# Folding the channel transform of a Fourier mixing layer into the weights on either side of it

### Which function is being tuned?

```python
def fourier_mix(zf, w_fourier):
    B, S, _ = zf.shape
    f = zf.reshape(B, S, FOURIER_GROUPS, FOURIER_GROUP_DIM).astype(jnp.float32)
    f = jnp.fft.fft2(f, axes=(1, 3), norm="ortho").real.astype(zf.dtype)
    f = jnp.einsum('bsgc,gcd->bsgd', f, w_fourier)
    return f.reshape(B, S, FOURIER_WIDTH)
...
def token_mixer(h, w_in, w_fourier, sink, rel_bias):
    z = h @ w_in
    zf = z[..., :FOURIER_WIDTH]
    ...
    f = fourier_mix(zf, w_fourier)
    a = banded_attention(q, k, v, sink, rel_bias)
    return jnp.concatenate([f, a], axis=-1)
...
        h = rmsnorm(x, norm_mix[l])
        x = x + token_mixer(h, w_in[l], w_fourier[l], attn_sink[l], rel_bias) @ w_out[l]
        h = rmsnorm(x, norm_ffn[l])
        x = x + expert_choice_moe(h, w_router[l], w_gate[l], w_up[l], w_down[l])
```

### What does the change do?

The real input to the channel transform needs only 128 real spectrum columns for each group, cosines of 0 to 64 and sines of 1 to 63. These are multiplied into the first 512 columns of `w_in` at the start: each group is transposed, split and multiplied with the table (`turn_weights`, `fold_weights`), and the result split again. The chunk loop then makes the spectrum of each token tile as one row of groups (`spectrum`), and `channels` goes. Class 3 is no longer stored or multiplied: its results are the mirrored ones of class 1. The even classes take one position table per group, the cosine for two groups of columns and the sine for the other two, with a short extra product for the columns of frequency 64. `w_fourier`, unfolded by a constant matrix, is multiplied into the rows of `w_out` during stage two (`maps`, `mix`).

```diff
-            squares(0)
-            split_hi(act, 0)
-            act.wait_ge(ab_mm, 2)
-            act.activation(ab_hi[:, :].rearrange("p g c -> p (g c)"), ab_psum, ACT.Copy).then_inc(ab_hi_done, 1)
-            act.wait_ge(const_in, 80)
+            act.wait_ge(const_in, 48)
+            act.activation(real_hi[:, :], real[:, :], ACT.Copy).then_inc(wt_hi_done, 1)
+            weights_turned(0)
+            weights_turned(1)
+            square(0, 0)
+            square(0, 1)
+            weights_folded(0)
+            weights_turned(2)
+            square(0, 2)
+            square(0, 3)
+            weights_turned(3)
+            deviation(0)
+            for g in range(1, FG):
+                weights_folded(g)
             body(0, False)
...
             def half_turn(c, i):
+                dve.wait_ge(near_out, c * 2 + (i + 1))
+                dve.wait_ge(f_mm, c * CH + (2 * i + 2))
+                first, second = near[:, i], ps[:, SPECTRUM_BANK + 2 * i + 1]
+                u, v = turn_sb[:, 0:FW], turn_sb[:, FW:2 * FW]
+                (a_cos, a_sin, a_top), (b_cos, b_sin, b_top) = parts(first), parts(second)
+                if i == 0:
+                    turn(a_cos, b_cos, parts(u)[0], ALU.subtract)
+                    turn(a_sin, b_sin, parts(v)[1], ALU.subtract)
+                    turn(a_top, b_top, parts(u)[2], ALU.subtract)
+                else:
+                    turn(a_cos, b_cos, parts(v)[0], ALU.subtract)
+                    turn(b_sin, a_sin, parts(u)[1], ALU.subtract)
+                    turn(a_top, b_top, parts(v)[2], ALU.subtract)
+                turn(first, second, both[:, i], ALU.add)
...
+            def even_turns(c):
+
+                dve.wait_ge(turn_done, c * TURN_STEPS + 8)
+                a, b = (both[:, i].rearrange("p (g c) -> p g c", c=DH) for i in range(2))
+                for r, one in ((0, ALU.add), (2, ALU.subtract)):
+                    start = CLASS_COLS[r].start
+                    main = turn_sb[:, start:start + FW].rearrange("p (g c) -> p g c", c=DH)
+                    turn(a[:, :, 1:], b[:, :, 1:], main[:, :, 1:], one)
+                    turn(a[:, 0:FG, 0], b[:, 0:FG, 0], main[:, 0:FG, 0], one)
+                    turn(a[:, FG:, 0], b[:, FG:, 0], turn_sb[:, start + FW:start + FW + FG], one)
...
-            bias_rows.evacuate(dve, ps[:, bank_of(1)])
+            dve.wait_ge(wt_hi_done, 1)
+            dve.tensor_tensor(real_lo[:, :], real[:, :], real_hi[:, :].bitcast(F32), ALU.subtract).then_inc(wt_lo_done, 1)
+            weights_turned(0)
+            weights_turned(1)
+            weights_folded(0)
+            weights_turned(2)
+            weights_turned(3)
             normalise(0)
-            split_lo(dve, 0)
-            dve.wait_ge(ab_hi_done, 1)
-            dve.tensor_tensor(ab_lo[:, :].rearrange("p g c -> p (g c)"), ab_psum,
-                              ab_hi[:, :].rearrange("p g c -> p (g c)").bitcast(F32), ALU.subtract).then_inc(ab_lo_done, 1)
-            dve.wait_ge(const_in, 80)
+            for g in range(1, FG):
+                weights_folded(g)
+            bias_rows.evacuate(dve, ps[:, 3])
...
+            def turn_weights(g):
+                if g % 2 == 0:
+                    w_landed(pe, g // 2)
+                if g >= 2:
+                    pe.wait_ge(wt_lo_done, g)
+                for k in range(KT):
+                    last = pe.transpose(turned_bank(g)[:, k * P:(k + 1) * P], w_raw[:, g // 2, k, (g % 2) * P:(g % 2 + 1) * P], ident[:, :])
+                last.then_inc(wt_mm, 1)
+
+            def fold_weights(g):
+                pe.wait_ge(wt_lo_done, g + 2)
+                if g >= 2:
+                    pe.wait_ge(w_lo_done, g - 1)
+                for k in range(KT):
+                    rows = slice(k * P, (k + 1) * P)
+                    last = three_pass(pe, folded_bank(g)[:, rows], wt_hi[:, g % 2, rows], wt_lo[:, g % 2, rows], real_hi[:, :], real_lo[:, :], True, True)
+                last.then_inc(wf_mm, 1)
+
+            def spectrum(c, i):
+                if i == 0:
+                    pe.wait_ge(z_act, c * 3)
+                    pe.wait_ge(z_dve, c * 3)
+                    pe.wait_ge(w_lo_done, FG)
+                elif i == 3:
+                    pe.wait_ge(turn_done, c * TURN_STEPS)
+                tokens = slice(QORDER[i] * P, (QORDER[i] + 1) * P)
+                for k in range(KT):
+                    if i == 0:
+                        pe.wait_ge(lo_done, c * KT + (k + 1))
+                    last = three_pass(pe, ps[:, SPECTRUM_BANK + i], h_hi[:, k, tokens], h_lo[:, k, tokens], w_hi[:, k, 0:FW], w_lo[:, k, 0:FW],
+                                      k == 0, k == KT - 1)
+                last.then_inc(f_mm, 1)
...
-            def channels(c, i):
-
-                if i == 0:
-                    pe.wait_ge(zf_lo_done, c * NF + NF)
-                elif i == 2:
-                    pe.wait_ge(uv_act, c * 2 + 1)
-                elif i == 3:
-                    pe.wait_ge(uv_dve, c * 4 + 2)
-                tokens = slice(QORDER[i] * P, (QORDER[i] + 1) * P)
-                for g in range(FG):
-                    out = pair(i)[:, g * 2 * FD:(g + 1) * 2 * FD]
-                    last = three_pass(pe, out, zf_hi[:, g, tokens], zf_lo[:, g, tokens], ab_hi[:, g], ab_lo[:, g], True, True)
-                last.then_inc(uv_mm, 1)
-
-            bias_rows.product(pe, ps[:, bank_of(1)])
-            pe.wait_ge(const_in, 80)
-            for g in range(FG):
-                for t, table in enumerate((cc, cs)):
-                    last = pe.matmul(ab_psum[:, (2 * g + t) * FD:(2 * g + t + 1) * FD], table, wf[:, g], start=True, stop=True)
-            last.then_inc(ab_mm, 1)
+            pe.wait_ge(const_in, 48)
+            turn_weights(0)
+            turn_weights(1)
+            fold_weights(0)
+            turn_weights(2)
+            fold_weights(1)
+            turn_weights(3)
+            fold_weights(2)
+            fold_weights(3)
+            bias_rows.product(pe, ps[:, 3])
+            pe.wait_ge(bias_rows.out, bias_rows.out_at)
             with pe.Fori(0, NCH) as c:
                 pe.wait_ge(x_normed, c * CH + CH)
+                pe.wait_ge(z_act, c * 3)
+                pe.wait_ge(v_done, c)
                 for k in range(KT):
-                    if k == 0:
-                        pe.wait_ge(uv_dve, c * 4)
-                        pe.wait_ge(uv_act, c * 2)
                     if k >= 4:
                         pe.wait_ge(lo_done, c * KT + (k - 3))
                     for j in range(CH):
                         last = pe.transpose(ps[:, k % 4, j * P:(j + 1) * P], x_sb[:, j, k * P:(k + 1) * P], ident[:, :])
                     last.then_inc(t_done, 1)
-                for g in range(V + 1):
-                    group(c, g)
-                channels(c, 0)
+                for i in range(CH):
+                    spectrum(c, i)
+                group(c, V)
                 group(c, V + 1)
-                channels(c, 1)
                 pe.wait_ge(z_act, c * 3 + 1)
                 for j in range(CH):
-                    last = pe.transpose(ps[:, bank_of(V), j * P:(j + 1) * P], z_sb[:, 0, j * P:(j + 1) * P], ident[:, :])
+                    last = pe.transpose(ps[:, TURN_BANK, j * P:(j + 1) * P], z_sb[:, 0, j * P:(j + 1) * P], ident[:, :])
                 last.then_inc(vt_done, 1)
-                group(c, V + 2)
-                channels(c, 2)
-                group(c, V + 3)
-                channels(c, 3)
-                group(c, V + 4)
-                group(c, K)
-
+                for g in range(V + 2, NG):
+                    group(c, g)
...
+TURNED = 2 * FW + 2 * (FW + FG)
+CLASS_COLS = {1: slice(0, 2 * FW), 0: slice(2 * FW, 3 * FW + FG), 2: slice(3 * FW + FG, TURNED)}
 
 
 class Classes:
 
 
-    ORDER = (1, 0, 3, 2)
+    ORDER = (1, 0, 2)
 
     def __init__(self):
         self.quarters = [SEQS[1] // RADIX // P, SEQS[0] // RADIX // P]
         self.units = [(n, r, s) for n in range(2) for r in self.ORDER for s in range(self.quarters[n])]
         self.number = {unit: i for i, unit in enumerate(self.units)}
-        self.tabled = [unit for unit in self.units if unit[1] != 3]
-        self.table = {unit: i for i, unit in enumerate(self.tabled)}
-        self.even = {unit: i for i, unit in enumerate(u for u in self.tabled if u[1] != 1)}
+        self.stages = [(0, 1), (0, 0), (0, 2), "mix 0", (1, 1), "mix 1", (1, 0), (1, 2)]
...
+            def maps():
+
+                pe.wait_ge(map_in, 32)
+                for g in range(FG):
+                    last = pe.matmul(bank(1, 3)[:, g * FD:(g + 1) * FD], wf[:, g], fold, start=True, stop=True)
+                last.then_inc(mix_mm, 1)
+
+            def mix(v):
+                pos = stages.index(f"mix {v}")
+                pe.wait_ge(w_out.lo_done, 2 * v + 2)
+                for b in range(BANKS):
+                    free_bank(pos, b)
+                    t, cols = mixed(v, b)
```

(191 more changed lines are left out.)

423 lines of the change are left out of this document (205 added, 218 removed).

### What did one profiled run look like?

The page is one execution under the profiler, slowest core; times in us unless marked ns, Lnnn a source line. Parts: engine busy times, 40 slices in busy tenths (PEclk is TensorE's granted clock), DMA queues, the critical chain, the costliest instruction groups (busy, mean ns, idle before and its releaser), DMA issues.

```text
span 2877.2 us, 42348 instructions
## 1 busy us (share of the span) xinstructions
PE 2735.3 (95%) x15529; PEld 2441.3 (85%) x15529; DVE 1459.4 (51%) x2928; ACT 1183.8 (41%) x2089; POOL 386.8 (13%) x301
## 2 busy tenths in 40 slices
PE   7999999699999992999999999999999999999996
PEld 6888878588888772999999999999999999999994
DVE  4343335466666776544544544444454454454458
ACT  4222215466666642444434334334334433433333
POOL 0000000222332210010111011011111101101100
PEclk9999999699999995999999999999999999999998
DMA  5223229545545423454554455454445445435545
GB/s 176 85 86 114 105 107 262 167 124 139 143 127 156 125 72 136 141 150 147 170 159 140 138 160 150 154 163 138 149 149 156 151 159 160 138 138 165 159 165 226
DMA packets 244326, 420.89 MB, mean 146 GB/s; under 512 B 12251, under 2 KB 94212, under 8 KB 243732
## 3 DMA queue, kind: packets, MB, share of 16 engines
q1 hardware_dynamic: 219204, 349.52, 37.0%
q0 software_dynamic: 25040, 70.33, 9.9%
HBM read 329.88 MB, written 92.02 MB: 147 GB/s over the span
## 4 chain that ended last, share of the span: by engine, by line
PE 58%; DVE 2%; issue 0%; DMA 0%; POOL 0%; ACT 0%; DVEq 0%; POOLq 0%; ACTq 0%
PE p_psum L127 19%; PE p_psum L129 18%; PE p_psum L128 18%; PE p_psum L2223 2%; DVE we_raw L2153 1%; PE p_psum L2210 1%; DVE we_raw L2139 0%; DMA p_xe<-h,p_idx_next 0%; DVE p_xe L2139 0%; DVE p_mid L2050 0%; PE p_psum L2314 0%; PE p_psum L2313 0%; DVE p_hot L2117 0%; POOL p_xe L1926 0%; DVE p_xe L2153 0%
## 5 line engine op out<-in xcount | busy, mean ns | idle before, releaser
L1609 DVE TENSOR_TENSOR we_lo<-we_raw,we_hi 128x1024 fp32r<-128x1024 f32 x384 | 466.9, 1224 | 596.7 <-ACT we_hi L1604 596.1
L127 PE MATMUL p_psum<-p_xT_hi,we_hi 128*128 128x384 f32 x2048 | 693.1, 338 | 0.0
L129 PE MATMUL p_psum<-p_xT_hi,we_lo 128*128 128x384 f32 x2048 | 685.4, 335 | 0.0
L128 PE MATMUL p_psum<-p_xT_lo,we_hi 128*128 128x384 f32 x2048 | 685.2, 335 | 0.0
L1604 ACT ACTIVATE we_hi<-we_raw 128x1024 fp32r<-128x1024 f32 x384 | 400.9, 1057 | 3.2 <-DMA we_raw<-w_gate 3.0
L128 PEld LDWEIGHTS p_psum<-p_xT_lo,we_hi 128*128 128x128 f32 x2048 | 384.7, 188 | 0.6
L127 PEld LDWEIGHTS p_psum<-p_xT_hi,we_hi 128*128 128x128 f32 x2048 | 384.4, 188 | 0.6
L129 PEld LDWEIGHTS p_psum<-p_xT_hi,we_lo 128*128 128x128 f32 x2048 | 384.5, 188 | 0.0
L127 PE MATMUL p_psum<-we_hi,p_hid_hi 128*128 128x512 f32 x768 | 300.3, 391 | 0.0
L129 PE MATMUL p_psum<-we_hi,p_hid_lo 128*128 128x512 f32 x768 | 299.0, 389 | 0.0
L128 PE MATMUL p_psum<-we_lo,p_hid_hi 128*128 128x512 f32 x768 | 298.8, 389 | 0.0
(11 more groups left out here) (282 smaller groups left out, 4331.5 us busy)
## 6 DMA issues: line engine op xcount, KB each, us to landing
we_raw<-w_gate SPq DMA_DIRECT2D x32, 2048.0 KB, 7.7
we_raw<-w_up SPq DMA_DIRECT2D x32, 2048.0 KB, 8.0
we_raw<-w_down SPq DMA_DIRECT2D x32, 2048.0 KB, 8.1
rows<-x POOLq DMA_DIRECT2D x12, 1024.0 KB, 6.6
turned<-p_w_raw SPq DMA_DIRECT2D x24, 512.0 KB, 4.1
in_q_raw<-zT SPq DMA_DIRECT2D x48, 256.0 KB, 4.5
rows<-x SPq DMA_DIRECT2D x24, 512.0 KB, 5.7
h<-p_h SPq DMA_DIRECT2D x24, 512.0 KB, 2.6
```

What stands on the lines that cost most here:

```text
L127: pe.matmul(out, lhi, rhi, start=first, stop=False)
L128: pe.matmul(out, lhi, rlo, start=False, stop=False)
L129: return pe.matmul(out, llo, rhi, start=False, stop=last)
L1609: dve.tensor_tensor(self.lo[:, n % self.HL, ks], self.raw[:, n % self.RAW, ks], self.hi[:, n % self.HL, ks].bitcast(F32), ALU.subtract).th ...
```

### How long did it take before?

| what | before |
|---|---|
| median of three runs | 2881.56 us (2881.49 to 2885.83) |
| span of the profiled execution, first to last instruction | 2877.2 us |
| mean granted TensorE clock in it | 0.974 of full |
| TensorE (PE) busy | 2735.3 us, 95% |
| weight loads (PEld) busy | 2441.3 us, 85% |
| VectorE (DVE) busy | 1459.4 us, 51% |
| ScalarE (ACT) busy | 1183.8 us, 41% |
| 430 to 500 us: PE, DVE, ACT busy of 70 | 66.28, 41.18, 41.44 |
| 430 to 500 us: DMA share, GB/s | 0.90, 255 |
| 500 to 570 us: PE busy of 70, granted clock | 43.80, 0.61 |

### What happened to the run time?

New time over old: 0.9871, so faster.

| what | before | after |
|---|---|---|
| median of the timed runs | 2881.52 us (2878.24 to 2885.83) | 2844.55 us (2843.71 to 2846.52) |
| span of the profiled execution | 2877.2 us | 2843.3 us |
| first transposes of token rows | 18.96 us | 44.96 us |
| from there to the first matmul of stage two | 401.6 us | 364.1 us |
| stage two, from its first to its last matmul | 110.4 us | 90.6 us |

The ratio after to before is 0.9871, 95% interval 0.9857 to 0.9885. The differences of the profile's five rows, +26.0, -37.5, -19.8, -1.2 and -1.4, add up to the 33.9 us between the spans; the medians lie 37.0 apart, and runs of one kernel spread over 3 to 8 us.

What follows compares the result with a forecast made beforehand. The prediction took TensorE to set the pace in stages one and two. Its terms, -34.3 (channel passes) - 24 (stage two matmuls) + 5 (waits) + 24 (start), gave -29 us, so 2852 us, 2836 to 2868 in 8 of 10 cases.

Steps and rivals of the forecast that it cites:

- Channel passes, -34.3 us: Stage one: the 24 channel transform passes of twelve 256-wide matmuls, 1.43 us each, all lie on the path; removing them saves 34.3 us.
- Start, +24 us: Before the token transposes: 32 weight transposes and 96 narrow matmuls, chained through splits, make the token transposes begin 24 us later.
- Stage two, -24 us of matmuls and +5 us of waits: Stage two: TensorE matmuls fall from 88.6 to some 65 us, 24 less; 5 us return as waits on splits and transfers.

### Why was the prediction right, and where its reason was not?

The main cause of the 37 us: the 24 passes of twelve 256-column matmuls that made the channel transform left stage one, where TensorE has hardly any idle time (3.2 us of waits in 396). The chunk loop became 37.5 us shorter, stage two 19.8 us, and the folding of `w_in` at the start took 26.0 us of it back.

- *Channel passes, -34.3 us.* Right. All of the passes were forecast to lie on the path. With two thirds of these matmuls taken out of the old kernel, all splits and copies left in, the time fell by 23.1 us, where 22.9 had been worked out. The loop lost 37.5 us: each later chunk 5.9 where four passes come to 5.7, and the first one 8.2, which also lost a wait of 1.4 us for the low part of a Fourier group.
- *Start, +24 us* for folding the channel table into `w_in` ahead of the row transposes. Right, 26.0. With the folding left out of the new kernel, the row transposes came at 23.27 us in place of 44.96, so the folding costs 21.7; the other 4.3, in a start whose loads come in another order, were not taken apart. The folding takes 32 us from the landing of the weights although its matmuls and transposes need 16 at full pace: 5.1 us are one wait behind the normalisation, and more than half of the 96 products lie 0.21 us apart in place of 0.11, in the first stretch and after that wait. After the wait the granted clock is 0.50, the 1.2 GHz level; in the first stretch the profile's clock column reads 1.00, and only the same pace shows the lower level. The Trainium skill (TensorE: Matmul & The Clock Gate, "What's actually happening") says that the throttled level is the default and activity releases it. The trace agrees: the pace rises from 0.21 to 0.11 us at 25.7 us, in a stretch in which TensorE worked with short pauses, and has fallen again after the wait of 5.1 us.
- *Stage two, -24 us of matmuls and +5 us of waits.* The sizes came out: 88.5 us of matmuls became 64.4, waits grew from 9.7 to 13.9, and what slower pace adds stayed (12.2 and 12.3). The reason was wrong: the prediction let every matmul taken away here count but for 5 us of waits, since TensorE was busy 66 of 70 us. Cutting 18 us of class 3 matmuls alone from the old kernel changed nothing (2882.9 against 2881.88 us); waits grew from 9.7 to 24.9 us and slower pace took the rest. Cutting 9 us of matmuls from the new one changed nothing either (2845.82 against 2844.55 us). So it is luck, as far as the runs show, that the sum of matmuls gave the length. Close behind TensorE stands ScalarE, in order: in the old kernel with fewer class 3 matmuls it stood 7.63 us at a piece of `w_out` that had not landed, ahead of the next unit's split. Putting those pieces in another order gave 6 us, with the class 3 matmuls cut or not. The transfers (a share of 1.08 from 460 to 480 us in the old kernel) are the second candidate, and less sure: cutting 2.9 MB of loads, alone or with the matmuls, gave nothing, and matmuls, order and 6 MB of rows together 10.3 us, where the part of the bytes, 3.7 us, is not clear of the noise. The change does all of these at once: it moves 20.71 MB in stage two in place of 26.93, places the `w_out` pieces anew, and drops six units of 24 with their splits.
- *What stays open.* The old kernel with all three cuts left stage two at 100.8 us, the change at 90.6, though both move the same bytes there (20.70 and 20.71 MB). These 10 us were not taken apart; 5.8 of them are the matmuls that the change has fewer, at full pace, and beside them it splits fewer rows, twelve of its 18 units at half the width.
- *The end, 2852 us against 2844.55.* The terms gave -29 us and the spans -33.9: 3.2 more in the loop, 0.8 in stage two and 2.6 behind it, 2 less by the start. The other 3 us lie between spans and timed runs, within the runs' spread.

### What carries over to other kernels?

A matmul taken out of a stretch without gaps is worth its pace; one taken out of a stretch where TensorE is 95% busy may be worth nothing, as 18 us of them were here, if an in-order split or a load ends just behind it. Before summing matmuls, look at what each of the other engines waits for there: a DMA share near 1, or a split of something that is needed only later, is a sign that a second limit may stand close. The work added ahead of the first loop was paid in full here, and over half of its products ran at half the pace; keep splits that TensorE waits for ahead of work that it does not.

### What did the runs show of the hardware?

- In streams of fp32r matmuls, each with its weight load, one with 128 or 130 columns took 0.11 us from start to start, one with 256 took 0.119, and one with 512 took 0.227: going from 256 columns to 130 saved almost nothing.
- The share of DMA time went over 1 at 268 GB/s (460 to 480 us, the old kernel), while another window of it (500 to 520 us) moved 293 GB/s at 0.84: bytes alone do not tell how full the transfers are.
- The granted clock in the profile read 1.00 from 12.9 to 25.5 us of the new kernel, while narrow matmuls lay 0.21 us apart; after a wait of 5.06 us the same distance stood beside 0.50. In that first stretch the distances tell the level; the column does not.
